# The first down projection by seven block products, with the modulation sums dealt out between its pairs

**Profiler page.** One profiled execution on the slowest core, in us unless ns is written; L12 is line 12 of the kernel. 1 busy time (PEld: TensorE's weight loads), 2 busy tenths in 40 slices (PEclk: granted clock), 3 DMA queues, 4 the chain that ended last, 5 costly groups with the idle time before them and its releaser, 6 DMA issues.

```text
span 2411.4 us, 28197 instructions
## 1 busy us (share of the span) xinstructions
PE 2321.9 (96%) x11002; PEld 1311.3 (54%) x11003; DVE 678.3 (28%) x1451; ACT 379.0 (16%) x808; POOL 0.2 (0%) x4
## 2 busy tenths in 40 slices
PE   6999999999999989999999899999999999999997
PEld 3464458888444768888888533333333333333333
DVE  1133345554751231220123312211122122221122
ACT  3222221111002212110233200000000000000001
POOL 0000000000000000000000000000000000000000
PEclk9999999999999999999999899999999999999999
DMA  9830032222684466444641399999986979999895
GB/s 383 307 126 0 28 122 86 87 86 82 201 294 146 173 214 197 152 144 156 206 147 66 127 410 418 418 418 418 400 357 258 418 308 416 418 418 418 342 418 213
DMA packets 212104, 602.68 MB, mean 250 GB/s; under 512 B 10691, under 2 KB 127683, under 8 KB 179011
## 3 DMA queue, kind: packets, MB, share of 16 engines
q1 hardware_dynamic: 209920, 599.04, 65.3%
q10 hardware_dynamic: 2114, 2.67, 0.3%
HBM read 600.62 MB, written 1.05 MB: 250 GB/s over the span
## 4 chain that ended last, share of the span: by engine, by line
PE 84%; DMA 7%; SPq 5%; DVE 2%; ACT 1%; issue 1%; DVEq 0%; ACTq 0%
PE bank L351 53%; PE bank L935 30%; DMA wring<-in_w_gu 6%; SPq L2086 4%; PE bank L960 1%; DMA wring<-in_ev_w_in 1%; ACT big L1072 1%; DVE big L1498 0%; DVE big L1492 0%; DVE tmp L1492 0%; DVE wring L1492 0%; PE bank L634 0%; ACT tmp L1072 0%; DVE hT L1492 0%; DVE big L1495 0%
## 5 line engine op out<-in xcount | busy, mean ns | idle before, releaser
L935 PE MATMUL bank<-wring,big 128*64 128x512 f32 x3456 | 773.8, 596 | 27.3 <-DMA wring<-in_w_gu 17.1
L351 PE MATMUL bank<-hT,wring 128*128 128x256 f32 (+1 forms) x2064 | 539.5, 419 | 4.3 <-ACT hT L1072 2.8
L935 PEld LDWEIGHTS bank<-wring,big 128*64 128x64 f32 x3456 | 235.4, 137 | 514.3 <-issue 442.4
L351 PEld LDWEIGHTS bank<-hT,wring 128*128 128x128 f32 x2064 | 391.9, 191 | 137.7 <-issue 85.6
L351 PE MATMUL bank<-big,wring 128*128 128x256 f32 (+1 forms) x1096 | 346.4, 478 | 5.9 <-DVE big L1495 3.1
L351 PEld LDWEIGHTS bank<-big,wring 128*128 128x128 f32 x1096 | 210.8, 193 | 138.9 <-issue 114.9
L1072 ACT ACTIVATE big<-bank 128x256 f32<-128x256 f32 (+2 forms) x227 | 105.0, 463 | 830.7 <-PE bank L960 502.3
L1495 DVE TENSOR_SCALAR big<-bank 128x512 f32<-128x512 f32 (+1 forms) x73 | 50.0, 684 | 476.5 <-PE bank L935 476.1
L351 PE MATMUL bank<-wring 128*128 128x256 f32 x704 | 161.1, 382 | 2.6 <-DVE wring L1492 2.6
L351 PEld LDWEIGHTS bank<-wring 128*128 128x128 f32 x704 | 134.9, 192 | 22.4 <-issue 3.8
L935 PE MATMUL bank<-big 64*128 64x256 f32 (+1 forms) x872 | 142.2, 466 | 0.5 <-ACT big L1072 0.5
(11 more groups left out here) (154 smaller groups left out, 1117.9 us busy)
## 6 DMA issues: line engine op xcount, KB each, us to landing
wring<-in_w_gu SPq DMA_DIRECT2D x256, 1024.0 KB, 16.6
wring<-in_w_down SPq DMA_DIRECT2D x128, 1024.0 KB, 16.3
wring<-in_ffn_w_up SPq DMA_DIRECT2D x44, 1024.0 KB, 5.2
wring<-in_mod_w SPq DMA_DIRECT2D x28, 1024.0 KB, 14.7
wring<-in_w_ada SPq DMA_DIRECT2D x24, 1024.0 KB, 8.1
wring<-in_mod_w SPq DMA_DIRECT2D x40, 512.0 KB, 4.6
wring<-in_ffn_w_down SPq DMA_DIRECT2D x16, 1024.0 KB, 5.3
wring<-in_w_in SPq DMA_DIRECT2D x14, 1024.0 KB, 5.1
```

The lines of the kernel that those rows point to most:

```text
L351: ins = pe.matmul(o, l, r, start=start, stop=stop, skip_group_check=True)
L935: ins = pe.matmul(o, l, r, start=start, stop=stop, skip_group_check=True)
```

**Old kernel.**

| engine | busy us | share of the span |
|---|---|---|
| TensorE, matmul | 2321.9 | 96% |
| TensorE, weight load | 1311.3 | 54% |
| VectorE | 678.3 | 28% |
| ScalarE | 379.0 | 16% |

**Computes.**

```python
FFN_DIM = 2816                       # 22 tiles of 128
def conv_ffn(h, w_up, conv_w, conv_b, w_down):
    a, b = jnp.split(h @ w_up, 2, axis=-1)
    a = dwconv3(a, conv_w) + conv_b
    return (jax.nn.silu(a) * b) @ w_down
...
    for i in range(DEPTH):
        mod_l = (silu_c @ mod_w[i] + mod_b[i])[:, None, :]
        mod_c = silu_cc @ mod_w[i] + mod_b[i]
        ...
        x = x + g2 * conv_ffn(modulate(rms_norm(x, norm2_g[i]), sh2, sc2),
                              ffn_w_up[i], ffn_conv_w[i], ffn_conv_b[i], ffn_w_down[i])
        if not last:
            ctx = ctx + g2c * conv_ffn(modulate(rms_norm(ctx, norm2_g[i]), sh2c, sc2c),
                                       ffn_w_up[i], ffn_conv_w[i], ffn_conv_b[i], ffn_w_down[i])
```

**Change tried.** The first 16 of the 22 input tiles of the down projection go by seven products of 8 matmuls with 256 columns; the other six tiles are multiplied directly (`d11` to `d22`). Sums of the weights are formed on VectorE for each output pair, sums of the activations once, in four iterations of the up projection. The 56 modulation steps are dealt out inside the four pairs, in VectorE's program order: 12, 14, 14 and 16. The sums live in other buffers, five reductions and row turns move within the pairs or behind them, and the weights of a pair go through five slots instead of seven, released together at the pair's end.

```diff
+        DSUM = [wring[:, 4 + i, :].rearrange("p (k s) -> p k s", k=8) for i in range(3)]
+        DPROD = {}
+        for p in range(4):
+            for x, name in enumerate(("first", "t2", "t1", "t3", "t4", "b21", "d11", "b22", "d12", "d21", "d22")):
+                DPROD[p, name] = 11 * p + x + 1
+
+        def down_banks(p):
+
+            return [bank[(5 * p + x) % 8][:, 0:S] for x in range(5)]
+
...
-        SUMMED = [(1, part) for part in range(5)]
-        at_half = [wring[:, NARROW + i // 2, D * (i % 2):D * (i % 2) + D] for i in range(10)]
-        MODW, ACCS = at_half[0:3], iter(at_half[3:])
-        ACC = [[next(ACCS) for w in range(2 if part < 2 else 1)] for m, part in SUMMED]
+        MODW = [wring[:, NARROW, 0:D], wring[:, NARROW, D:], hT[:, 6:8, :].rearrange("p a s -> p (a s)")]
+        sum0, sum1, sum2 = (t.rearrange("p a s -> p (a s)") for t in (tmp[:, 0:2, :], tmp[:, 2:4, :], big[:, 22:24, :]))
+        sum3 = wring[:, NARROW + 4, D:]
+        ACC = [(sum0, sum1), (sum2, sum3), (sum0,), (sum1,), (sum2,)]
...
+                    if i == 2:
+                        ring_now[0] = range(4)
+                        PAIR_SLOT["free_down"] = max(ring_use[x][1] for x in range(4, NARROW)) + 1
...
+                ring_now[0] = (0, 1, 2, 3, NARROW + 1)
+                handed_back[len(places), NARROW + 1] = True
+                ring_use[NARROW + 1][1] = len(places) - 1
...
+            def down_seven(late):
+
+                w = ffn_w_down[0]
+
+                def group(p, g):
+                    return [colsrc(w, 256 * p, 256, k0 + 4 * g, k0 + 4 * g + 4) for k0 in (0, 8)]
+
+                def act(k0, th):
+                    return [big[:, k0 + k, S * th:S * th + S] for k in range(8)]
+
+                def run(p, name, o, mats, movs, start=False):
+
+                    n = len(mats)
+                    for k in range(n):
+                        mm(o, mats[k], movs[k], start and k == 0, k == n - 1, G("dn_prod") if k == n - 1 else None)
+
+                wsum = [WSUM[k // 4][:, :, k % 4, :] for k in range(8)]
+                for p in range(4):
+                    x0, x1, y0, y1, z = down_banks(p)
+                    DPROD["slots", p] = len(stream)
+                    wg = [slot(group(p, g)).rearrange("p (h k n) -> p h k n", h=2, k=4) for g in range(2)]
+
+                    def raw(h, nh):
+                        return [wg[k // 4][:, h, k % 4, P * nh:P * nh + P] for k in range(8)]
+
+                    def sums(t):
+                        return [wsum[k][:, t, :] for k in range(8)]
+
+                    def direct(nh):
+                        return [wd[:, k, P * nh:P * nh + P] for k in range(6)]
+
+                    def kept(x):
+                        return [DSUM[x][:, k, :] for k in range(8)]
+
+                    if p == 0:
+                        pe.wait_ge(G("st_out"), NPAIR - 1)
+                        pe.wait_ge(G("st_c11"), NPAIR - 1)
+                        pe.wait_ge(G("st_act"), 16)
+                    if p >= 2:
+                        pe.wait_ge(G("dn_res"), 2 * (p - 1))
+                    if p == 3:
+                        freed(pe, ("mod", 1, 0))
+                    run(p, "first", x0, raw(0, 0), act(0, 0), True)
+                    if p == 0:
+                        late()
+                        pe.wait_ge(G("dn_hsum"), 4)
+                    pe.wait_ge(G("dn_wsum"), 2 * p + 2)
+                    run(p, "t2", x1, sums(1), kept(1), True)
+                    if p == 2:
+                        freed(pe, ("mod", 1, 5))
+                    if p == 3:
+                        freed(pe, ("mr", 1, 0))
+                    run(p, "t1", y0, sums(0), kept(0), True)
+                    pe.wait_ge(G("dn_u2"), p + 1)
+                    run(p, "t3", x1, sums(2), act(0, 1))
+                    if p == 0:
+                        pe.wait_ge(G("st_out"), NPAIR)
+                        pe.wait_ge(G("st_c11"), NPAIR)
+                    else:
+                        pe.wait_ge(G("dn_c11"), p)
+                    run(p, "t4", y1, sums(3), act(8, 1), True)
+                    run(p, "b21", x0, raw(1, 0), act(8, 0))
+                    if p:
+                        pe.wait_ge(G("dn_res"), 2 * p)
+                    if p == 1:
+                        turn_rows(1, 5, 4)
+                    if p == 2:
+                        reduce(1, 0, 1)
+                    if p == 3:
+                        reduce(1, 1, 4)
+                        reduce(1, 2, 6)
+                    wd = slot(colsrc(w, 256 * p, 256, 16, 22)).rearrange("p (k n) -> p k n", n=256)
+                    if p == 0:
+                        pe.wait_ge(G("st_act"), FC)
+                    run(p, "d11", x0, direct(0), [big[:, 16 + k, 0:S] for k in range(6)])
+                    pe.wait_ge(G("dn_c22"), p + 1)
+                    run(p, "b22", y0, raw(1, 1), kept(2))
+                    run(p, "d12", y0, direct(1), [big[:, 16 + k, 0:S] for k in range(6)])
+                    if p == 2:
+                        turn_rows(1, 0, 7)
+                    if p == 3:
+                        turn_rows(1, 1, 5)
+                    run(p, "d21", y1, direct(0), [big[:, 16 + k, S:T2] for k in range(6)])
+                    run(p, "d22", z, direct(1), [big[:, 16 + k, S:T2] for k in range(6)], True)
+                    for i in range(3):
+                        done()
+                ring_now[0] = range(RING)
+                for i in (4, 5, 6, NARROW, NARROW + 2, NARROW + 3, NARROW + 4):
+                    handed_back[len(places), i] = False
+                    ring_use[i][1] = len(places) - 1
+                pe.wait_ge(G("dn_res"), 6)
+                pe.wait_ge(G("dn_c11"), 4)
 
...
-            turn_rows(1, 3)
-            turn_rows(1, 4)
+            turn_rows(1, 2, 4)
 
 
             norm(2)
+            reduce(1, 3, 6)
+            reduce(1, 4, 4)
             win = od_w_in[0]
             project([("rk", 0), ("rk", 1)], colsrc(win, 768), 2, T2)
             turn_rows(*IN_NORM[2])
+            turn_rows(1, 3, 6)
             project([("rq", 0), ("rq", 1)], colsrc(win, 512), 2, S)
+            turn_rows(1, 4, 7)
             project_rows("v1", win, 1024, 2, range(4))
...
+            def down_seven():
+
+                for p in range(4):
+                    act.wait_ge(G("dn_prod"), DPROD[p, "first"])
+                    if p:
+                        act.wait_ge(G("dn_c22"), p)
+                    A(PART[0][0], down_banks(p)[0], ACT.Copy).then_inc(G("dn_p1"), 1)
+                    if p >= 2:
+                        take_rows(1, p - 2)
+                take_rows(1, 2)
+
...
+                def down_weight_sums(p, g):
+
+                    at, uses, last = places[DPROD["slots", p] + g]
+                    ws = wring[:, at, :].rearrange("p (h k n) -> p h k n", h=2, k=4)
+                    b11, b12, b21, b22 = ws[:, 0, :, 0:P], ws[:, 0, :, P:], ws[:, 1, :, 0:P], ws[:, 1, :, P:]
+                    t1, t2, t3, t4 = (WSUM[g][:, t] for t in range(4))
+                    dve.wait_ge(w_full[at], 16 * (uses + 2))
+                    if p:
+                        dve.wait_ge(G("dn_prod"), DPROD[p - 1, "t4"])
+                    else:
+                        dve.wait_ge(G("st_prod"), PRODUCTS[NPAIR - 2 + g, "t4"])
+                    link(TT(t1, b12, b11, SUB))
+                    link(TT(t2, b22, t1, SUB))
+                    TT(t3, b22, b12, SUB)
+                    TT(t4, b21, t2, SUB).then_inc(G("dn_wsum"), 1)
+
+                def down_hidden_sums(jj):
+
+                    k = 2 * jj - 8
+                    if k == 0:
+                        dve.wait_ge(w_used, PAIR_SLOT["free_down"])
+                    a11, a21 = big[:, k:k + 2, 0:S], big[:, k:k + 2, S:T2]
+                    a12, a22 = big[:, k + 8:k + 10, 0:S], big[:, k + 8:k + 10, S:T2]
+                    s1, s2, s4 = (DSUM[x][:, k:k + 2, :] for x in range(3))
+                    dve.wait_ge(G("st_act"), 2 * jj + 2)
+                    link(TT(s1, a21, a22, ADD))
+                    link(TT(s2, s1, a11, SUB))
+                    TT(a21, a11, a21, SUB)
+                    TT(s4, a12, s2, SUB).then_inc(G("dn_hsum"), 1)
+
+                def add_to_x(c, hf, src):
+
+                    return STT(xT[:, c, S * hf:S * hf + S], src, modv[:, 0, 40 + c, hf:hf + 1],
+                               xT[:, c, S * hf:S * hf + S], MUL, ADD)
+
+                steps = iter([(part, t, x) for part in range(5) for t in range(8) for x in range(len(ACC[part]))])
+
+                def accumulate(count):
+
+                    for i in range(count):
+                        part, t, x = next(steps)
+                        n, acc = 8 * part + t, ACC[part][x]
+                        if x == 0:
+                            dve.wait_ge(G(f"modw_in{n % 3}"), 16 * (n // 3 + 1))
+                        if t == 0 and x == 0 and part >= 2:
+                            full(dve, ("mr", 1, 0 if part < 4 else 1))
```

(138 more changed lines are left out.)

**Predicted.** TensorE was taken to bound the first down projection; 13.8 us saved by block products less 13.6 us of waits for VectorE (5.4, 3.7 and 4.5) made a draw: 2411 us predicted, range 2402 to 2419.

**Effect.** New time over old: 1.0049, so close to no change.

The changed kernel took 2423.45 us (median of 6 runs, 2417.96 to 2427.68) against 2412.04 us: ratio 1.0049, 95% interval 1.0039 to 1.0060, slower by 11.4 us. The profiled execution took 2423.55 us, its span is 2421.7 us.

What follows compares the result with a forecast made beforehand.

Steps and rivals of the forecast that it cites:

- The gain: First down projection on TensorE: block products take 34.6 instead of 38.1 us a pair, 13.8 us saved in all.
- The waits: TensorE waiting for VectorE in the down projection: about 5.4 us in pair 0, 3.7 in pair 1, 4.5 in pairs 2 and 3.
- The rows of the first pair: Pair 0's first modulation rows, behind two loads, land about 624 us; VectorE's sum ends at 626, TensorE wants it at 620.5.
- a draw: Sum over the down projection: 13.8 us saved less 13.6 us of waits; within 0.2% had chance 0.40.
- The forecast's way to a slower kernel: Hidden sums (2.75 us in each of four up projection iterations) delay the product and rows come later in all pairs: 2420 us.

**Why the prediction was wrong.**

**Main cause.** The change is slower because TensorE came to wait for VectorE in the down projection and ahead of the next norm, 17.1 us in all where it had no wait before, and because behind the three long waits its clock stood at the lower level for some us, which cost another 6.6 us. Against these 23.7 us stand 15 us saved. VectorE has modulation steps ahead of the sums that TensorE needs, and in the first two output pairs the rows for these steps land late: they are queued behind weights, and the first came 8 us after their issue. With the loads of the rows left out, and VectorE's steps and order unchanged, these two waits were gone and the kernel took 2400.8 us instead of 2423.45; 18.9 us of that gain lie between the projection's start and the end of the first projection of layer 1, about 3 us in later layers. The third long wait, ahead of the last pair, stayed at 3.6 us there; it hangs on a reduction that VectorE waits for, and went only when VectorE's order was changed as well.

**The gain was sized rightly.** 352 passes of 512 columns against 640 of 256 at half the time each was put at 13.8 us. With VectorE's order mended and the row loads left out, the way from the first product to the next norm took 143.6 us instead of 158.1: 14.6 us less, 1.0 of them from two reductions that only moved behind the norm. (The kernel took 2395.2 us, but some 4 us of that come from shorter waits in the expert layers.) VectorE did all its added work there, 42 us in the whole kernel, and no product waited for it. So neither the products nor the amount of VectorE's work are the trouble.

**The waits were found, and are a little longer.** The prediction expected TensorE to wait for VectorE 5.4 us in the first pair, 3.7 in the second and 4.5 in the third and fourth, for the reasons that the trace then showed. The trace has 6.4, 4.9 and 0.3 + 4.7, and 0.8 us ahead of the norm, which was not foreseen: 17.1 instead of 13.6. The rows of the first pair were put at about 624 us, and VectorE could begin with them at 625.7.

**The step that failed: the sum ended at the waits.** The forecast set the 13.8 us saved against 13.6 us of waits, "a draw". It has no term for what TensorE does after it has idled: the slow passes behind a wait stood at nothing, and they measured 6.6 us, the largest part of the miss; the waits, put 3.5 us too short, are the next. Behind the three long waits the granted clock was 0.50 to 0.61 over the next 3 to 6 us, where the lower of the two levels is 0.5 (1.2 GHz), and 124 passes took 6.6 us longer than at 0.216 us each. When TensorE was kept busy in the waits with matmuls that nobody reads, its own work started as late as before, the clock stayed at 1.00 with the transfers still running, 6.3 of the 6.6 us went, and the kernel took 2419.7 us, with 2.9 us lost again ahead of the norm and in it. So it is the idle time that costs twice, and not the transfers beside the products. The Trainium skill, "TensorE: Matmul & The Clock Gate", section "Part 1: The HAM clock gate (the "warmup" mystery)", says that the array's clock is gated by how busy the engine has been of late; this trace agrees, with 0.50 right behind the first wait.

**The account.** Passes -14.0, two reductions that moved behind the norm -1.0, waits +17.1, slow clock +6.6: +8.7 us. The trace has the norm 10.1 us later, counted from the projection's start (168.2 us instead of 158.1); gaps of one or two tenths between passes, which the list of waits leaves out, make up about 1 us of the rest (168.2 - 143.6 us of the run without waits, less 17.1 and 6.6). The measured 11.4 us lie near it.

**The chances.** Slower had 0.25, within 0.2% had 0.40, and 2423 us lay above the range, which ended at 2419. The forecast's way to a slower kernel, at 2420 us, was that the sums of the activations hold up the up projection and that the rows come later than estimated in all pairs. The first did not happen: TensorE is busy without a gap from 500 to 608 us, and the down projection starts at 608.85 us instead of 608.44. The second did in part: the waits in the first two pairs are 1.0 and 1.2 us longer than estimated. So the time came out near 2420 us for another reason than that way gave.

**Mending the order alone doesn't bring the gain.** With the sum that TensorE waits for ahead of the modulation steps, and two steps of the third pair moved back, the first three pairs ran through and the kernel took 2411.6 us, level with before. The limit had moved: VectorE then waited up to 7.3 us for rows in the last pair, and TensorE 2.5 us ahead of that pair, 2.9 us in it and 4.0 us ahead of the norm; the last two were followed by slow passes. Before the change late rows cost nothing: VectorE waited 20.9 us for them ahead of its steps, and TensorE had no idle time in the projection. No run kept the rows and made them land earlier, so it isn't shown that a complete kernel reaches the 15 us.

**What to carry to other kernels.**

When a transformation puts an engine's results into another's inner loop, what that engine does ahead of each result gets a deadline, and so do the transfers that it waits for: put the result first in its program, and issue side loads so that they land before the step that uses them, or keep the side work out of the loop. Here the first step alone brought the kernel from 2423.5 to 2416.3 us; earlier loads were not run, only a kernel without them. Price a wait of TensorE with the slower passes behind it: here 16 us of long waits cost 22.6. If only a part of the waits can be removed, look first at what the following ones hang on, since the gain can turn up there as a new wait.

**What the runs showed of the hardware.**

Matmuls whose result nobody reads, 68 passes of 256 columns put into three waits, kept the granted clock at 1.00 in the waits and behind them. The passes behind took 6.3 us less, and the kernel's median fell by 3.75 us, with runs that overlap.

Over all runs, waits of 2.0 to 6.4 us were followed by stretches that lost 1.5 to 2.5 us; one of 2.5 us was followed by 16 passes in 3.5 us, at full speed. The runs don't show what decides it.

Without the 20 MB of row loads TensorE's waits for the expert layers' loads, some 600 us later, fell from 16.4 to 13.6 us. Why they did isn't shown.
